# Hybrid conv and sparse attention layer: conv groups ahead of the first logits, taps by group, squares on ScalarE, roots behind the last exponential

### Which function is being tuned?

```python
mod = silu(c) @ w_ada + b_ada;  shift, scale, gate = split(mod)
h = rmsnorm(x) * (1 + scale) + shift
cb, cc, cx, cz, q, k, v, az, qi, ki, wi = split(h @ w_in)     # conv parts 512 wide, 8 heads of 64
u = cc * cx                                                  # conv branch
conv_out = cb * (conv_b + sum(conv_w[j] * shifted(u, 2 - j) for j in range(3)))
score = sum_h wi[h] * relu(qi[h] @ layernorm(ki).T)           # causal; top 256 keys of each query
logits[h] = q[h] @ k.T / 8 - slope[h] * dist                  # selected keys only
attn_out[h] = softmax(logits[h]) @ v[h]
y = group_rmsnorm(concat(conv_out, attn_out)) * gain * silu(concat(cz, az))    # groups of 64
out = rmsnorm(x + gate * (y @ w_out)) * final_gain
```

### Which lines change?

On VectorE the splits of value tiles 5, 6 and 7 move to later places among the steps of the selection. On TensorE the queries are turned first, conv groups 0 and 1 come next, then logits 0, the first half of group 2 and logits 1; the other half of group 2 and all of group 3 go into heads 0 and 1 of the loop, and the matmuls that spread the gate into head 2. The conv banks all lie in `ps_p`. GpSimd applies the conv taps group by group. The squares of attention pairs 0 to 2 go from VectorE to ScalarE. All square roots stand behind the last exponential, and conv y is normalised, turned and projected only behind the last weighed sum, with `project_out(0)` and `project_out(1)`. Slabs wo0 to wo5 are split in other heads than before.

```diff
         y_sq, y_c, o_raw, tap_out = row(late_a, 0), row(late_a, 4), row(late_a, 5), late_a[:, 3, HALF:HALF + P]
+        o_sq = late_a[:, 0, HALF:HALF + HD]
         conv_in = late_b[:, 0:CT, 0:2 * CW].rearrange("p t (a n) -> p t a n", a=2)
...
         var_done = sem("var_done")
+        o_squared = sem("o_squared")
+        u_ready = sem("u_ready")
         rs_root = sem("rs_root")
...
-            return ps_p if t % 2 else ps_l[:, 1, :].rearrange("p (a n) -> p a n", a=2)
+            return ps_p[:, t % 2, 0:2 * CW].rearrange("p (a n) -> p a n", a=2)
...
                                 ALU.mult).then_inc(u_made, 1)
-            pool.wait_ge(u_made, CT)
-            before = u.rearrange("p (t n) -> p t n", t=CT)[:, :, 0:HALO]
-            G.tensor_scalar(before, before, own[:, 1:2], 0.0, ALU.mult, ALU.add).then_inc(u_made, 1)
-            pool.wait_ge(conv_first, CT)
-            for j in range(2):
-                for t in range(CT):
-                    n = j * CT + t
+                pool.wait_ge(u_made, t + 1)
+                before = u[:, t * CW:t * CW + HALO]
+                G.tensor_scalar(before, before, own[:, 1:2], 0.0, ALU.mult, ALU.add).then_inc(u_ready, 1)
+                pool.wait_ge(u_ready, t + 1)
+                dst = conv_t[:, t * P:(t + 1) * P]
+                for j in range(2):
+                    n = 2 * t + j
                     if n > 0:
                         pool.wait_ge(conv_tap, n)
-                    tap = V_CW + n
+                    tap = V_CW + j * CT + t
                     G.tensor_scalar(tap_out, u[:, t * CW + j:t * CW + j + P], vec[:, tap:tap + 1], 0.0, ALU.mult,
...
                     pool.wait_ge(conv_scaled, n + 1)
-                    dst = conv_t[:, t * P:(t + 1) * P]
+                    if j == 0:
+                        pool.wait_ge(conv_first, t + 1)
                     G.tensor_tensor(dst, dst, tap_out, ALU.add).then_inc(conv_tap, 1)
...
                 act.wait_ge(w_used, USED[f"cx{t}"] + 1)
-                A.activation(conv_in[:, t], bank_of_conv(t)[:, :, 0:CW], ACT.Copy).then_inc(conv_copied, 1)
+                A.activation(conv_in[:, t], bank_of_conv(t), ACT.Copy).then_inc(conv_copied, 1)
+            def conv_first_tap(t):
+                act.wait_ge(u_ready, t + 1)
+                A.activation(conv_t[:, t * P:(t + 1) * P], u[:, t * CW + 2:t * CW + 2 + P], ACT.Identity,
+                             scale=vec[:, V_CW + 2 * CT + t:V_CW + 2 * CT + t + 1],
+                             bias=vec[:, V_CB + t:V_CB + t + 1]).then_inc(conv_first, 1)
...
             conv_copy(1)
-            conv_copy(2)
+            conv_first_tap(0)
             softmax_exp(0)
-            conv_copy(3)
-            softmax_exp(1)
+            conv_first_tap(1)
...
+            def squares(pr):
+                act.wait_ge(o_taken, pr + 1)
+                for h in (2 * pr, 2 * pr + 1):
+                    if h > 0:
+                        act.wait_ge(o_squared, h)
+                    A.activation(o_sq, o_raw[:, h * HD:(h + 1) * HD], ACT.Square,
+                                 accum_out=var[:, 1, h:h + 1]).then_inc(o_squared, 1)
             def attention_root(pr):
-                act.wait_ge(var_done, 1 + 2 * (pr + 1))
+                if pr < 3:
+                    act.wait_ge(o_squared, 2 * (pr + 1))
+                else:
+                    act.wait_ge(var_done, 3)
                 for h in (2 * pr, 2 * pr + 1):
...
                 turned_p_high(h)
-                if 1 <= h < HEADS - 1:
+                if h == 2:
+                    conv_first_tap(3)
+                if h < HEADS - 1:
                     softmax_exp(h + 1)
                 if h == 0:
-                    act.wait_ge(u_made, CT + 1)
-                    for t in range(CT):
-                        A.activation(conv_t[:, t * P:(t + 1) * P], u[:, t * CW + 2:t * CW + 2 + P], ACT.Identity,
-                                     scale=vec[:, V_CW + 2 * CT + t:V_CW + 2 * CT + t + 1],
-                                     bias=vec[:, V_CB + t:V_CB + t + 1]).then_inc(conv_first, 1)
-                if h == 4:
-                    act.wait_ge(var_done, 1 + 2)
+                    conv_copy(2)
+                if h == 1:
+                    conv_first_tap(2)
+                    conv_copy(3)
+                if h == 3:
+                    squares(0)
+                if h == 5:
+                    squares(1)
+                if h == 6:
+                    act.wait_ge(var_done, 1)
                     A.activation(rs[:, 0, 0, :], var[:, 0, :], ACT.Sqrt, scale=1.0 / HD, bias=eps[:, 0:1]).then_inc(rs_root, 1)
-                if h == 5:
-                    mixed_high(0, 0, CT, ps_p[:, 0, :])
-                if h == 6:
                     attention_root(0)
                     attention_root(1)
-                if h < 6:
-                    slab_high(f"wo{h}")
+                if h == 7:
+                    mixed_high(0, 0, CT, ps_p[:, 0, :])
+                for i in {1: (0,), 2: (1,), 3: (2, 3), 4: (4,), 6: (5,)}.get(h, ()):
+                    slab_high(f"wo{i}")
+            squares(2)
             attention_root(2)
...
                        16: [(value_low, 1)], 18: [(value_low, 2)], 21: [(gate_z, 1)], 24: [(value_low, 3)],
-                       29: [(value_low, 4)], 31: [(value_low, 5)]}
+                       29: [(value_low, 4)]}
             for i in range(BITS + 1):
...
             link(V.tensor_tensor_scan(rank[:, 1], equal[:, 1], equal[:, 1], rank[:, 0, HALF - 1:], ALU.add, ALU.max))
-            value_low(6)
+            value_low(5)
             link(V.scalar_tensor_tensor(equal, rank, cnt[:, 1:2], equal, ALU.is_le, ALU.mult))
             link(V.scalar_tensor_tensor(rank, score2, level[:, 0:1], equal, ALU.is_le, ALU.subtract))
+            value_low(6)
+            V.scalar_tensor_tensor(score2, rank, NEG, neg_dist, ALU.mult, ALU.add).then_inc(selected, 1)
             value_low(7)
-            V.scalar_tensor_tensor(score2, rank, NEG, neg_dist, ALU.mult, ALU.add).then_inc(selected, 1)
             dve.wait_ge(selected, 1)
...
                 dve.wait_ge(o_taken, pr + 1)
-                for h in (2 * pr, 2 * pr + 1):
+                for h in (2 * pr, 2 * pr + 1) if pr == 3 else ():
                     at = slice(h * HD, (h + 1) * HD)
...
                     mask(h + 2)
-                if h == 1:
+                if h in (2, 4, 6):
+                    sum_out(h // 2 - 1)
+                if h == 2:
                     dve.wait_ge(gate_spread, 1)
                     V.tensor_scalar(gate_all, ps_p[:], 1.0, None, ALU.mult).then_inc(gate_copied, 1)
-                if h in (2, 4, 6):
-                    sum_out(h // 2 - 1)
                 if h == 3:
                     conv_gate()
-                if h == 4:
+                if h == 7:
                     conv_norm()
-                if h == 5:
+                    normalise(0)
+                    normalise(1)
                     mixed_low(0, CT, ps_p[:, 0, :])
-            normalise(0)
-            normalise(1)
             normalise(2)
...
-            for t in range(CT):
-                if t == 0:
-                    pe.wait_ge(v_low, 6)
-                    pe.wait_ge(own_joined, 2)
-                elif t == 1:
-                    pe.wait_ge(z_done, 2)
-                    pe.wait_ge(q_scaled, 2)
-                    for half in range(2):
-                        turn_heads(q_raw, half, q_turned)
-                    pe.wait_ge(cb_copied, 1)
-                else:
-                    pe.wait_ge(conv_copied, t - 1)
-                    if t == CT - 1:
-                        pe.wait_ge(v_low, NT)
-                        logits(0)
-                for a, name in enumerate((f"cc{t}", f"cx{t}")):
-                    if t == CT - 1 and a == 1:
-                        logits(1)
-                    pe.wait_ge(*loaded(name))
-                    dst, whole = bank_of_conv(t)[:, a, 0:CW], part(ring_raw, name, k=KT, n=P)
-                    for kt in range(KT):
-                        last = T.matmul(dst, whole[:, kt, :], own_h[kt // 4][:, kt % 4, :], start=(kt == 0),
-                                        stop=(kt == KT - 1))
-                    last.then_inc(w_used, 1)
+            def conv_half(t, a):
+                if a == 0:
+                    if t == 0:
+                        pe.wait_ge(own_joined, 2)
+                        pe.wait_ge(cb_copied, 1)
+                    elif t == 1:
+                        pe.wait_ge(q_scaled, 2)
+                    else:
+                        pe.wait_ge(conv_copied, t - 1)
+                name = ("cc", "cx")[a] + str(t)
+                pe.wait_ge(*loaded(name))
+                dst, whole = bank_of_conv(t)[:, a, :], part(ring_raw, name, k=KT, n=P)
+                for kt in range(KT):
+                    last = T.matmul(dst, whole[:, kt, :], own_h[kt // 4][:, kt % 4, :], start=(kt == 0), stop=(kt == KT - 1))
+                last.then_inc(w_used, 1)
```

(32 more changed lines are left out.)

### What does the profiler show before the change?

One profiled execution on the slowest core, in us unless ns is written; L12 is line 12 of the kernel. 1 busy time (PEld: TensorE's weight loads), 2 busy tenths in 40 slices (PEclk: granted clock), 3 DMA queues, 4 the chain that ended last, 5 costly groups with the idle time before them and its releaser, 6 DMA issues.

```text
span 264.1 us, 3055 instructions; the slowest of 8 cores (257.0 to 264.1 us)
## 1 busy us (share of the span) xinstructions
PE 219.3 (83%) x1089; PEld 183.6 (70%) x1089; DVE 191.2 (72%) x328; ACT 136.0 (51%) x178; POOL 145.2 (55%) x133
## 2 busy tenths in 40 slices
PE   0236459999978999999989999998686999789990
PEld 0226448888856688888868888887575979678860
DVE  0496699980645689998889799519990369998845
ACT  1564386785696544601751630374200399679522
POOL 7510847736479307630892786399980148953330
PEclk9999999999965999999999999999977999979996
DMA  6999999939100048004904540995449920000622
GB/s 168 266 330 323 337 345 324 344 120 295 64 0 0 0 122 277 0 0 105 286 9 144 183 151 3 304 310 180 116 130 280 349 83 0 0 1 2 234 85 81
DMA packets 11075, 41.94 MB, mean 159 GB/s; under 512 B 1458, under 2 KB 1458, under 8 KB 10036
## 3 DMA queue, kind: packets, MB, share of 16 engines
q1 hardware_dynamic: 10772, 41.72, 49.3%
q10 hardware_dynamic: 288, 0.03, 0.1%
HBM read 41.22 MB, written 0.52 MB: 158 GB/s over the span
## 4 chain that ended last, share of the span: by engine, by line
PE 48%; DVE 15%; DMA 14%; POOL 9%; ACT 6%; issue 3%; SPq 3%; DVEq 0%; POOLq 0%
POOL late_b L493 8%; DMA ada<-w_ada 8%; DMA ring_raw<-stream 7%; PE ps_l L1132 4%; PE ps_l L1023 3%; PE ps_l L1022 3%; PE ps_l L1024 3%; PE ps_p L1022 3%; PE ps_p L1023 3%; PE ps_p L1024 2%; PE ps_m L1132 2%; PE ps_m L1237 2%; SPq L353 2%; DVE pt L913 2%; PE ps_m L1072 2%
## 5 line engine op out<-in xcount | busy, mean ns | idle before, releaser
L437 POOL TENSOR_TENSOR ring_lo<-ring_raw,ring_hi 128x1024 fp32r<-128x1024 f32 x31 | 74.1, 2411 | 55.1 <-ACT ring_hi L536 50.3
L536 ACT ACTIVATE ring_hi<-ring_raw 128x1024 fp32r<-128x1024 f32 x31 | 32.4, 1056 | 34.7 <-DMA ring_raw<-stream 34.7
L853 DVE TENSOR_SCALAR_CACHE_REDUCE over<-score,cand 128x1024 bf16<-128x1024 f32 x32 | 40.9, 1278 | 0.9
L1132 PE MATMUL ps_l<-wv_hi,h_both 128*128 128x512 f32 x96 | 30.2, 389 | 0.0
L493 POOL TENSOR_TENSOR late_b<-late_b,ring_raw 128x1024 f32<-128x1024 f32 x8 | 22.3, 2786 | 7.7 <-ACT ring_raw L647 6.8
L756 DVE CUSTOM_DVE_ANT_0 ada<-ada,ps_m,vec 128x1024 f32<-128x1024 f32 x16 | 19.8, 1273 | 4.0 <-DMA ada<-w_ada 4.0
L1132 PEld LDWEIGHTS ps_l<-wv_hi,h_both 128*128 128x128 f32 x96 | 18.0, 188 | 3.8
L1132 PE MATMUL ps_l<-wv_lo,h_both 128*128 128x512 f32 x48 | 18.7, 389 | 0.0
L907 DVE CUSTOM_DVE_ANT_0 logit<-ps_l,score 128x1024 f32<-128x1024 f32 x8 | 9.7, 1216 | 9.4 <-PE ps_l L1186 9.4
L1237 PEld LDWEIGHTS ps_m<-v_s,pt 128*128 128x128 f32 x128 | 15.6, 193 | 0.7
L448 POOL TENSOR_TENSOR x_in<-x_in,r_all 128x1024 f32<-128x1024 f32 x5 | 12.1, 2410 | 7.2 <-DVE h_both L764 7.2
(11 more groups left out here) (221 smaller groups left out, 591.8 us busy)
## 6 DMA issues: line engine op xcount, KB each, us to landing
ring_raw<-stream SPq DMA_DIRECT2D x47, 512.0 KB, 6.3
ada<-w_ada SPq DMA_DIRECT2D x8, 1024.0 KB, 26.0
x_in<-xt SPq DMA_DIRECT2D x8, 512.0 KB, 11.0
wv_raw<-w_v SPq DMA_DIRECT2D x4, 512.0 KB, 8.6
k_raw<-w_k SPq DMA_DIRECT2D x1, 512.0 KB, 14.3
late_b<-xo SPq DMA_DIRECT2D x1, 512.0 KB, 5.2
late_b<-final_gain SPq DMA_DIRECT2D x1, 512.0 KB, 5.9
out<-late_a SPq DMA_DIRECT2D x2, 256.0 KB, 2.4
```

The lines of the kernel that those rows point to most:

```text
L437: G.tensor_tensor(part(ring_lo, name), part(ring_raw, name), part(ring_hi, name).bitcast(F32), ALU.subtract).then_inc(w_low, 1)
L536: A.activation(part(ring_hi, name), part(ring_raw, name), ACT.Copy).then_inc(w_high, 1)
L853: link(V.tensor_scalar(over[:], score[:], cand[:, 0:1].bitcast(F32), 0.0, ALU.is_ge, ALU.add, accum_out=cnt[:, 0:1]))
L1132: ins = T.matmul(dst, h[:, kt, tok], w[:, kt, :], start=(i == 0), stop=(i == 3 * KT - 1))
```

### What were the times without the change?

| what | value |
|---|---|
| time, median of 2 runs | 269.61 us (268.92 to 270.3) |
| the profiled execution | 265.89 us; slowest core's span 264.1 us, cores 257.0 to 264.1 us |
| busy TensorE / VectorE / GpSimd / ScalarE | 219.3 / 191.2 / 145.2 / 136.0 us |
| split of a slab, high part (L536, ScalarE) | 1.056 us each |
| split of a slab, low part (L437, GpSimd) | 2.411 us each |
| chain of waits, shares by engine | TensorE 48%, VectorE 15%, DMA 14%, GpSimd 9%, ScalarE 6% |

### Faster or slower?

New time over old: 1.020, so slower.

| what | before | changed |
|---|---|---|
| time, median | 270.92 us (10 runs) | 274.81 us (11 runs; 272.81 to 277.21) |
| ratio of the times, 95% interval | | 1.020 (1.015 to 1.025) |
| profiled execution, slowest core's span | 265.89 us, 264.1 us | 273.29 us, 271.5 us |

What follows compares the result with a forecast made beforehand. The prediction took one chain that changes engine, with VectorE's selection waiting for value tile 5's split, as the bound. It summed -10 + 8.5 + 0.5 to about -1 us: 268.5 us, range 264.0 to 273.5.

Steps and rivals of the forecast that it cites:

- The first logits come about 9 us earlier: Before the head loop: with value tile 5's split out of the way, selection ends before conv group 1; logits start about 9 us earlier.
- The last exponential ends at about 232 us, 10 us earlier: End of the head loop's exponentials: estimated at about 232 us instead of 242.25, 10 us earlier.
- 3 given back: Head loop, by the third head: cx2, conv group 3 and the gate's matmuls, moved in, take back about 3 us.
- 3 won again: Head loop: squares off VectorE and one pair of table loads fewer (2 x 1.28 us) give some 3 us.
- The end loses 8.5 us: Behind the last exponential: first output half ready about 22.1 us after it instead of 13.6, 8.5 us lost.
- the landing of wo6: Behind the first output projection, which frees its ring slot: slab wo6 lands 4.35 us later.
- The lower clock costs about half a microsecond: TensorE behind the last exponential: idle gaps may lower its granted clock and cost another half microsecond.
- The strongest way to the other side: Head loop gains only 6 us, held by ScalarE's squares and two slabs in head 3; late slabs cost 9 to 10; about 273 us.

### Why was the prediction wrong?

The main cause of the measured outcome: moving the first two output projections behind the last weighed sum. That alone, on a kernel that otherwise keeps the conv normalisation inside the head loop and takes 265.0 us, made it 274.9 us; the whole change takes 274.8, the kernel before 269 to 271. The two projections free the ring slots of the last two weight slabs (wo6 and wo7), so these are loaded late; ScalarE, which runs in order, stands for the first of them (6.4 us on the changed kernel's slowest core) with the turned copies of attention y behind it; and TensorE, with idle times in between, multiplies at the lower clock.

The prediction said 268.5 us, range 264.0 to 273.5, as 10 us won up to the last exponential against 8.5 lost behind it and half a microsecond for the clock. Measured were 4.7 won and 10.6 lost on the median core, and 6.9 won and 13.3 lost between the slowest cores of the two executions. The gain, the loss and the clock's share all missed toward the slower side. Step by step:

1. *The first logits come about 9 us earlier, as the selection no longer waits for value tile 5.* The mechanism was right: the queries' split went from 196.8 to 187.5 us, and the logits started right behind conv group 1, at 195.4 us, 9.4 us earlier than on the slowest core before. But that start of 205 us was one core's. On the eight cores the first logits had started between 195.9 and 204.8, median 199.5, and the gain on the median core was 3.8 us.
2. *The last exponential ends at about 232 us, 10 us earlier.* **This term failed.** Its own parts (9, then 3 given back and 3 won again) add up to 9, not 10. It ended at 233.5 on the median core, which had been at 238.2 before: 4.7 us. On the slowest core it ended at 235.4, 6.9 earlier: of the 9.4 us won at the first logits the loop gave back 2.5. There the granted clock fell to half in head 5, behind two idle times of 1.23 and 0.48 us: a weighed sum took 3.51 us instead of 1.90. With conv y and the two projections put back into the loop the whole kernel won 4 to 5 us (265.03 us, ratio 0.983, 0.971 to 0.995), half of what was put into the sum.
3. *The end loses 8.5 us, 22.1 instead of 13.6, because the last two slabs wait for projections that now stand behind the last weighed sum.* Right in mechanism, and **this term failed in size too**: the stretch from the last exponential to the first output half was 27.0 us on the slowest core. Its terms, forecast (they add up to 21.8, not 22.1) and then measured there: the last weighed sum behind the exponential 6.6 and 7.3; conv y's turn and copies 2.8 and 3.4; the first projection 1.4 and 2.9, as it ran at the lower clock; from the freed slot to wo6 4.35 and 3.4; from there to the end of wo7's split on ScalarE 3.5 and 6.3, of which ScalarE stood 3.04 for wo7; GpSimd's split of wo7 2.4 and 2.4; the last projections 0.7 and 1.35. So the landing of wo6, the term on which the forecast leaned, was not what it had too small; the slow first projection and the wait for wo7 were.
4. *The lower clock costs about half a microsecond.* **This term failed too.** On every core the mean granted clock was 0.50 in the three microseconds on either side of its first projection, where the kernel before had 0.83 to 1.00 from 240 to 252 us, and on the slowest core two projections took 5.3 us instead of 2.8. The clock and the late slabs were not separated cleanly: with the slabs in memory of their own (and two late inputs loaded early with them) the kernel took 271.8 us (3.0 less), with matmuls that keep TensorE busy 273.9 (0.9 less, not clear of noise, though its last 8 fillers held the last projections up by about 1.8 us on the slowest core), and with both 268.5 (6.4 less). With both, the stretch was 20.7 us; what is left over the 14.8 of before, 5.9 us, is close to the serial chain that was moved there: two projections (2.8 us) and 3.6 us from the last weighed sum to the first projection (241.0 to 244.6 in that kernel).
5. *The strongest way to the other side was a loop that gains only 6 us and late slabs that cost 9 to 10; then about 273 us.* Its sizes came near what happened, its reasons did not. The squares on ScalarE, named there as what would hold the loop, did not: each took 0.25 us and a read of 0.19, and TensorE's waits in head 5 were for VectorE. And with the late slabs taken away the kernel won 3.0 us, not 9.

Normalising conv y late neither cost nor gave time in sum. It saves the loop a pair of table loads of 1.28 us each and work on VectorE, and with it the last exponential came 3.3 us earlier (236.8 to 233.5, against the kernel with only the projections moved), but the stretch behind became 3.3 us longer (22.1 to 25.4). The two cancel on the median core, and the times of 274.9 and 274.8 us are equal within their intervals. The Trainium skill, "ScalarE activation tables: per-element evaluation and per-set limits", section "What a function is on this engine", puts functions of different sets one table load of 1283 ns apart; the traces agree with their 1.28 us.

On the clock, the traces show 0.50 after idle times of 1.60 and 2.49 us on the changed kernel's slowest core, and 1.00 in the kernel with fillers in these places and the slabs outside the ring. The Trainium skill, "TensorE: Matmul & The Clock Gate", section "What's actually happening", says that a gate sets the array's clock by how busy it has been, down to 1.2 GHz; the traces agree.

Open: why the first late slab was split 6.4 us after its load was issued (247.62 to 254.06) on the slowest core of the kernel with only the projections moved. On its other seven cores this took 3.3 to 4.1 us, and 3.3 on the changed kernel's slowest core (248.97 to 252.30). The loads of two slabs and of two late inputs are issued one right after the other in both; their order was not varied. The kernel with only the projections moved was not run with the slabs outside the ring, so how its 9.9 us split is argued from the changed kernel's runs.

### What carries over to other kernels?

Before a use of a buffer is moved later, look up what its release starts: in a ring, the use of one slab times the load of the slab a whole ring later, and an engine that takes that slab in program order holds back all that stands behind it. Work that fills idle time inside a loop also keeps TensorE's clock up; behind the loop it is serial, and, as here, it may run at half the speed. And size a gain on the median of the cores, not on the slowest core of one execution: a late load on that core is won back once, and the next slowest core sets the time.

### What did the runs show of the hardware that was not expected?

- Short idle times came ahead of a halved clock: 1.23 and 0.48 us in head 5 of the changed kernel, and then 3.51 us for a weighed sum of 1.90. The same idle times had no such effect on four other cores (granted clock 1.00 from 224 to 236 us; it was 0.72 to 0.86 on the slowest core and three more).
- 17 matmuls that nobody reads (7 and 10, 0.23 us each) ahead of the last weighed sum and of the first projection kept the granted clock at 1.00 from 240 to 260 us. That was the kernel with the slabs outside the ring, where it was worth 3.3 us of time (271.8 to 268.5).
- A multiplication on VectorE of two operands in SBUF took 2.52 us beside GpSimd's split, while the same shape with an operand in PSUM took 0.69 (changed kernel's timeline, slowest core):

```profile
215.56 4.72 POOL L440 TENSOR_TENSOR ring_lo<-ring_raw,ring_hi 128x1024 fp32r<-128x1024 f32 x2
...
220.60 0.69 DVE L916 TENSOR_TENSOR late_a<-ps_p,c_b 128x512 f32<-128x512 f32 x1 [0.36 <-PE ps_p L1109]
221.33 2.52 DVE L917 TENSOR_TENSOR late_a<-late_a 128x512 f32<-128x512 f32 x1
...
220.91 5.16 POOL L440 TENSOR_TENSOR ring_lo<-ring_raw,ring_hi 128x1024 fp32r<-128x1024 f32 x2 [0.62 <-ACT ring_hi L540]
```

  The Trainium skill, "SBUF — State Buffer", section "SBUF: two separate sides", says that VectorE with two SBUF inputs and GpSimd lock each other out for a whole instruction; these rows fit: VectorE's 2.52 us begin inside the first of the two splits from 220.91 and end half a microsecond after it would be over (2.4 us each), and the pair took GpSimd 5.16 us instead of the 4.72 of the pair before.
